# Projection and gate logits in one stage by Strassen's identities, gates kept in DRAM, output product by the same identities

**Profile.** How to read it: one execution, slowest core, us unless ns; L and a number is a source line. 1 busy time by engine, 2 the same in 40 slices (tenths; PEclk the granted TensorE clock), 3 DMA queues, 4 the chain that set the end, 5 groups by cost and what they waited for, 6 DMA issues and landing times. The chain is left out here.

```text
span 4426.5 us, 77342 instructions
## 1 busy us (share of the span) xinstructions
PE 3979.1 (90%) x30131; PEld 2433.4 (55%) x30131; DVE 1634.9 (37%) x3198; ACT 1231.0 (28%) x2251; POOL 521.4 (12%) x777
## 2 busy tenths in 40 slices
PE   5999999987769999589885999998699999999799
PEld 3555555544436666456554777777355555555444
DVE  3002333215556666366664666664011111111100
ACT  3002222113335445255553455544000000000000
POOL 0000000000001111355541111121000000000000
PEclk9999999999979999799997999998799999999999
DMA  3121222122231221211111111111410101100133
GB/s 93 58 78 47 85 81 81 68 74 62 64 95 31 52 52 29 59 39 47 42 42 44 32 44 39 47 25 27 147 31 24 31 14 31 31 24 24 71 115 97
DMA packets 304718, 240.93 MB, mean 54 GB/s; under 512 B 89382, under 2 KB 274604, under 8 KB 295724
## 3 DMA queue, kind: packets, MB, share of 16 engines
q1 hardware_dynamic: 288700, 197.83, 15.5%
q0 software_dynamic: 13424, 38.87, 2.7%
q10 hardware_dynamic: 2304, 0.26, 0.0%
HBM read 155.41 MB, written 81.48 MB: 54 GB/s over the span
## 5 line engine op out<-in xcount | busy, mean ns | idle before, releaser
L325 PE MATMUL z_acc<-hT,z_wt 128*128 128x424 f32 (+1 forms) x2320 | 826.0, 519 | 5.5 <-DMA z_wt<-in_w_in 5.5
L2469 PE MATMUL m_gp<-hT,m_wg 128*128 128x424 f32 (+1 forms) x1920 | 702.9, 519 | 35.3 <-DMA m_wg<-in_w_oa 35.3
L325 PEld LDWEIGHTS z_acc<-hT,z_wt 128*128 128x128 f32 x2320 | 441.9, 191 | 388.5 <-issue 388.5
L2469 PEld LDWEIGHTS m_gp<-hT,m_wg 128*128 128x128 f32 x1920 | 365.9, 191 | 352.7 <-issue 352.7
L2475 PE MATMUL m_op<-m_o,m_wg 128*128 128x424 f32 (+1 forms) x960 | 359.9, 518 | 0.0
L2487 ACT ACTIVATE m_sg<-m_gp 128x424 f32<-128x424 f32 (+1 forms) x120 | 62.6, 522 | 994.8 <-PE m_gp L2469 994.8
L970 PE MATMUL a_S<-a_kh,a_qb 96*128 96x512 f32 (+3 forms) x640 | 283.8, 538 | 24.1 <-DMA a_kh<-kT 14.9
L1297 PE MATMUL s_kn<-s_wuk,s_ckT 128*128 128x512 f32 x528 | 292.5, 636 | 5.9 <-ACT s_sq L1375 5.0
L2475 PEld LDWEIGHTS m_op<-m_o,m_wg 128*128 128x128 f32 x960 | 182.4, 190 | 157.9 <-issue 157.9
L2500 DVE SCALAR_TENSOR_TENSOR m_sg<-m_sg,m_op 128x424 f32<-128x424 f32 (+1 forms) x80 | 47.5, 594 | 587.5 <-PE m_op L2475 587.5
L2554 PE MATMUL y_acc<-y_wo,y_mb 128*128 128x512 f32 (+1 forms) x544 | 235.3, 595 | 22.9 <-DMA y_mb<-mT 22.9
(11 more groups left out here) (370 smaller groups left out, 5737.1 us busy)
## 6 DMA issues: line engine op xcount, KB each, us to landing
zT<-z_xm SPq DMA_DIRECT2D x17, 1056.0 KB, 4.0
s_ck<-in_cache_ckv SPq DMA_DIRECT2D x256, 64.0 KB, 1.8
z_wt<-in_w_in SPq DMA_DIRECT2D x29, 512.0 KB, 4.0
zT<-z_st SPq DMA_DIRECT2D x12, 1056.5 KB, 6.1
r_xs<-zT SPq DMA_DIRECT2D x48, 256.0 KB, 3.3
m_wg<-in_w_in SPq DMA_DIRECT2D x24, 512.0 KB, 4.0
mT<-m_macc POOLq DMA_DIRECT2D x8, 1056.0 KB, 5.5
n_xin<-in_x_prompt SPq DMA_DIRECT2D x16, 512.0 KB, 3.2
```

Source lines behind the costliest of these rows:

```text
L325: last = nc.tensor.matmul(acc[c][:, 0:tn], wt[:, u, k], hT[:, k, t0:t0 + tn], start=(k == 0), stop=(k == KD - 1))
L2469: last = nc.tensor.matmul(gp[i % 2][:, 0:tn], wg[:, k, q], hT[:, q, t0:t0 + tn], start=(q == 0), stop=(q == KD - 1))
```

**Timings so far.**

- median of 3 runs: 4427.19 us
- the profiled execution: its own time: 4427.99 us
- its span: 4426.5 us
- TensorE (PE) busy: 3979.1 us, 90%
- VectorE (DVE) busy: 1634.9 us, 37%
- ScalarE (ACT) busy: 1231.0 us, 28%
- GpSimd (POOL) busy: 521.4 us, 12%
- mean granted TensorE clock: 0.956
- DMA: 240.93 MB, mean 54 GB/s

**Computes.**

```
h = rms_norm(x, norm_g)
z = h @ w_in                     # 1024 x 7200
a_x, a_g, b_s, b_g, c_q, c_kv, c_pe, c_g, gate_logits = split(z)
o_a = rg_lru(causal_conv(a_x)) * silu(a_g)
o_b = rwkv7_mix(token_shift(b_s)) * silu(b_g)
o_c = attend(queries(c_q), rms_norm(c_kv), c_pe) * silu(c_g)
g_a, g_b, g_c = split(sigmoid(gate_logits))        # 3 x 1024 columns
merged = g_a * (o_a @ w_oa) + g_b * (o_b @ w_ob) + g_c * (o_c @ w_oc)
y = x + merged @ w_out
```

**Change tried.**

**The paired stage** (`trunk_phase`). 53 column tiles instead of 29: the 24 tiles of gate logits are taken here too, and stored, after a tanh, to a new array gT in DRAM. One tile (28) is computed alone, as before but in chunks of 352 tokens. The other 52 go in 26 pairs. A pair of tiles is a product of 2x2 blocks (2 column tiles, 2 halves of 512 features, 2 halves of 1056 tokens), which is done with 7 block products instead of 8; each is 4 feature tiles x 3 chunks of 352 tokens, 12 products of TensorE. VectorE makes five sums of weights for each pair, and once at the start five sums of blocks of hT. The first two block products are copied out by ScalarE, each to two places; the other five are added or subtracted by VectorE, 8 operations of 128x1056. PSUM has two slots for block products. The LRU branch runs in 20 steps of up to 512 tokens, one in each pair from the 6th on. The code of the stage is written out, without loops.

**The order.** The norm phase is followed by the prep phase, whose weights POOL loads during the norm phase, and then by the paired stage, whose first weights SP loads during the prep phase. The wait for the 25 small outputs goes from the end of the prep phase to the end of the prompt attention.

**The merge** no longer computes gate logits: it reads gT, 3 x 1056 KB for each n. hT is no longer kept. oaT and ocT are loaded by SP in the RWKV phase (behind the first frame's loads), obT by POOL in the merge.

**The output product.** 8 pairs of token blocks, each pair with 7 block products of 4 products x 512 columns, instead of 8; five sums of weights at the start (three on VectorE, two on GpSimd), five sums of mT blocks a pair, and 12 VectorE operations of 128x512 a pair, where two blocks took 4. The last 64 tokens are done as before. The result is written over x.

The diff, cut:

```diff
+            @block.gpsimd
+            def _(g):
+                latents.load_prep(g, A)
...
+HALF = TT // 2
+CH3 = HALF // 3
+GATES = 3 * D // P
+SINGLE = 28
+PAIRED = [(n, n + 4) for n in range(4)] + [(n, n + 1) for n in range(8, 28, 2)] + [(n, n + 1) for n in range(29, 53, 2)]
...
+LRU_PART = [512, 512, 512, 512, NS]
+LRU_STEPS = [(n, c) for n in range(4) for c in range(5)]
+LRU_FROM = 6
...
+    ORDER = (3, 4, 2, 5, 1, 7, 6)
+    SUMS = (2, 5, 1, 7, 6)
+    WSUM = {2: (1, 0, 1, 1, ALU.add), 5: (0, 0, 0, 1, ALU.add), 1: (0, 0, 1, 1, ALU.add),
+            7: (0, 1, 1, 1, ALU.subtract), 6: (1, 0, 0, 0, ALU.subtract)}
+    ADDS = {2: ((1, 0, 1), (1, 1, -1)), 5: ((0, 1, 1), (0, 0, -1)), 1: ((1, 1, 1), (0, 0, 1)), 7: ((0, 0, 1),), 6: ((1, 1, 1),)}
...
+                for q in range(NQ + 1):
+                    if q:
+                        store(q - 1, 0)
+                        if q < NQ:
+                            sp.wait_ge(prod, first(q) + 2)
+                            sp.wait_ge(w_r, 5 * q)
+                            ahead.load_pair(sp, A, q + 1)
+                        if len(tiles(q - 1)) > 1:
+                            store(q - 1, 1)
...
+                for q in range(1, NQ + 1):
+                    pe.wait_ge(ahead.w_in, 32 * q)
+                    for at, m in enumerate(ORDER):
+                        free(q, at)
+                        if m in SUMS:
+                            pe.wait_ge(w_r, 5 * (q - 1) + SUMS.index(m) + 1)
+                        if q == 1 and m in H_AT:
+                            pe.wait_ge(h_r, H_AT[m])
+                        w = ws[:, SUMS.index(m)] if m in SUMS else wt[:, 0, 0:KH] if m == 3 else wt[:, 1, KH:]
+                        slot = (first(q) + at) % 2
+                        for i in range(3):
+                            for k in range(KH):
+                                last = nc.tensor.matmul(acc[slot][:, i, 0:CH3], w[:, k], HB[m][:, k, i * CH3:(i + 1) * CH3], start=(k == 0), stop=(k == KH - 1))
+                        last.then_inc(prod, 1)
+                        if m == 2 and q in STEP:
+                            lru(STEP[q])
...
+                for q in range(1, NQ + 1):
+                    both = tile_kind(tiles(q - 1)[-1]) == "gate"
+                    mix(q - 1, 0)
+                    if both:
+                        mix(q - 1, 1)
+                    copies(q, 0)
+                    if q in STEP:
+                        lru_conv(STEP[q])
+                    copies(q, 1)
+                    if not both:
+                        mix(q - 1, 1)
+                    if q in STEP:
+                        lru_gates(STEP[q])
+                        lru_root(STEP[q])
...
+                tt(hx[:, 1], B(0, 0), B(0, 1), ALU.add).then_inc(h_r, 1)
+                tt(hx[:, 2], B(1, 0), B(1, 1), ALU.add).then_inc(h_r, 1)
+                tt(hx[:, 0], B(0, 0), B(1, 1), ALU.add).then_inc(h_r, 1)
+                v.wait_ge(prod, 1)
+                v.wait_ge(h_r, 3)
+                tt(B(0, 1), B(0, 1), B(1, 1), ALU.subtract).then_inc(h_r, 1)
+                for m in SUMS[:3]:
+                    weight_sum(1, m)
...
+                def adds(q, m):
+                    at = ORDER.index(m)
+                    v.wait_ge(prod, first(q) + at + 1)
+                    src = acc[(first(q) + at) % 2][:, :, 0:CH3]
+                    n = 8 * (q - 1) + UPTO[m] - len(ADDS[m])
+                    for r, c, sign in ADDS[m]:
+                        n += 1
+                        if (q, r, c) in done:
+                            v.wait_ge(took_v, done[q, r, c])
+                        else:
+                            v.wait_ge(took_a, 2 + 2 * (q - 1) + (1 if c else 2))
+                        y = half(q, r, c)
+                        tt(y, y, src, ALU.add if sign > 0 else ALU.subtract).then_inc(took_v, 1)
+                        done[q, r, c] = n
+                    weight_sum(q + 1, m)
...
+                for q in range(1, NQ + 1):
+                    both = tile_kind(tiles(q - 1)[-1]) == "gate"
+                    mix(q - 1, 0)
+                    if q in STEP:
+                        lru_taps(STEP[q])
+                    if both:
+                        adds(q, 2)
+                    else:
+                        mix(q - 1, 1)
+                        adds(q, 2)
+                    if q in STEP:
+                        lru_drive(STEP[q])
+                    adds(q, 5)
+                    adds(q, 1)
+                    if q in STEP:
+                        lru_scan(STEP[q])
+                    adds(q, 7)
+                    adds(q, 6)
...
+                branches.load(sp, oaT, ocT)
...
+                loads(0)
+                sp.wait_ge(prod, 5)
+                loads(1)
+                for n in range(KD):
+                    sp.wait_ge(m_r, 10 * (n + 1))
+                    sp.dma_start(mT[n], macc[:, n % 2]).then_inc(stored[n % 2], 16)
+                    if n + 2 < KD:
+                        loads(n + 2)
...
+                g.dma_start(ob[:], obT.rearrange("n p t -> p n t")).then_inc(b_in, 16)
...
+                            last = nc.tensor.matmul(acc[x % 8][:, 0:tn], wb[:, n % 2, k, q], o[k][:, q, t0:t0 + tn], start=(q == 0), stop=(q == 3))
...
+                        nc.vector.scalar_tensor_tensor(out=out, in0=sg[:, u, k, t0:t0 + tn], scalar=1.0, in1=acc[x % 8][:, 0:tn],
+                                                       op0=ALU.add, op1=ALU.mult).then_inc(took, 1)
+                        if k:
+                            v.wait_ge(took, x + 1)
+                            nc.vector.tensor_tensor(m, m, out, ALU.add).then_inc(m_r, 1)
...
+    ORDER = (2, 5, 1, 4, 3, 7, 6)
+    USES = {2: ((1, 0, 1), (1, 1, -1)), 5: ((0, 0, -1), (0, 1, 1)), 1: ((0, 0, 1), (1, 1, 1)), 4: ((0, 0, 1), (1, 0, 1)),
...
+                load_m(0)
+                for q in (0, 3, 1, 2):
+                    r, c = q // 2, q % 2
+                    sp.dma_start(B(r, c), A["w_out"][0, r * W:(r + 1) * W, c * W:(c + 1) * W].rearrange("(k p) n -> p k n", p=P)).then_inc(wo_in[q], 16)
+                load_x(0)
+                load_m(1)
+                load_x(1)
...
+                        for k in range(KH):
+                            last = nc.tensor.matmul(acc[at][:], left(i, m, k), right(m, k), start=(k == 0), stop=(k == KH - 1))
+                        last.then_inc(y_pe, 1)
...
+                for m in (7, 6):
+                    at, r0, c0, r1, c1, op = WSUM[m]
+                    for q in (2 * r0 + c0, 2 * r1 + c1):
+                        g.wait_ge(wo_in[q], 16)
+                    g.wait_ge(w_r, WORD.index(m))
+                    g.tensor_tensor(ws[:, at], B(r0, c0), B(r1, c1), op).then_inc(w_r, 1)
...
+                            stt(out=y, in0=acc[at][:], scalar=0.5 * sign, in1=y, op0=ALU.mult, op1=ALU.add).then_inc(y_v, 1)
+                            n += 1
+                            done[r, c] = n
+                        if at in (2, 3, 4) and i + 1 < PAIRS_:
+                            token_sums(i + 1, ((2, 5), (1, 7), (6,))[at - 2])
...
-        norm_phase(nc, A, hT, ident)
-        outs = ctx.enter_context(nc.semaphore("outs"))
-        with ExitStack() as first:
-            later = Later(nc, first, outs)
-            trunk_phase(nc, A, O, hT, ident, zT, oaT, later)
-            prep_phase(nc, A, O, hT, ident, qT, kT, v_d, later)
-        prompt_attention_phase(nc, A, ident, zT, qT, kT, v_d, ocT)
+        later = Later(nc, ctx)
+        with ExitStack() as front:
+            hT = front.enter_context(nc.sbuf_tensor("hT", [P, KD, TT], F32))
+            ahead = Ahead(nc, front)
+            with ExitStack() as first:
+                latents = Latents(nc, first)
+                norm_phase(nc, A, hT, ident, latents)
+                prep_phase(nc, A, O, hT, ident, qT, kT, v_d, latents, ahead)
+            trunk_phase(nc, A, O, hT, ident, zT, gT, oaT, later, ahead)
+        prompt_attention_phase(nc, A, ident, zT, qT, kT, v_d, ocT, later.outs)
         sample_attention_phase(nc, A, O, ident, zT, qT, ocT)
-        rwkv_phase(nc, A, O, ident, zT, obT)
-        merge_phase(nc, A, hT, oaT, obT, ocT, mT)
-        out_phase(nc, A, O, mT, outs)
+        with ExitStack() as back:
+            branches = Branches(nc, back)
+            rwkv_phase(nc, A, O, ident, zT, obT, oaT, ocT, branches)
+            merge_phase(nc, A, gT, obT, mT, branches)
+        out_phase(nc, A, O, mT, later.outs)
```

More of the change, by code:

```diff
@@ new lines, in full, with half @@
+        def full(q, r):
+            return (took_a, 2) if q == 0 else (took_v, 8 * (q - 1) + 7 + r)
+        def half(q, r, c):
+            t0 = 1 + c * HALF
+            return st[:, buf(q, r), t0:t0 + HALF].rearrange("p (c n) -> p c n", c=3)
+        ALL = [(q, r, n) for q in range(NQ + 1) for r, n in enumerate(tiles(q))]
+        mixed = [n for _, _, n in ALL if tile_kind(n) in ("shift", "silu")]
+        shifted = [n for n in mixed if tile_kind(n) == "shift"]
```

(37 more changed lines are left out.)

781 lines of the change are left out of this document (442 added, 339 removed).

**Estimate beforehand.** TensorE's passes were taken to bound trunk, merge and output phase. Terms -211.9 - 5.2 + 3 - 2.7 + 6.8 + 4 - 17.6 - 2.4 - 0.6 = -226.6 on 4426.5 gave 4199.9, forecast 4201 us, range 4165 to 4265.

**Effect.** Change in run time: -5.2%.

The changed kernel took **4193.48 us** (median of 4 runs, 4184.93 to 4199.62); beside it the kernel before took 4424.29 us (4 runs, 4418.01 to 4429.64). The ratio is 0.9477, 95% interval 0.9454 to 0.95. The profiled execution took 4190.19 us.

The account below looks back on a forecast made before the run.

Parts of the forecast that it names:

- as laid out: Paired stage: one pair's timeline, with the tightest spare time 4.5 us, on VectorE at the third block product.
- Rivals A: Paired stage: handing over between engines costs a wait of 3 us in each of 26 pairs, 4279 us; chance 0.15.
- B: Paired stage: PSUM slots freed far too late in every pair; no gain from 8.7 us a pair, 4461 at 10; chance 0.03.
- +3: Norm phase: GpSimd's 4 MB of loads beside it slow the x loads, 0 to 12 us, taken as 3 us longer.
- ±16: Prep phase: unchanged on average, but its rhythm can shift by 1 us a block, 16 us either way.
- +6.8: Gaps around prep and attention's start: 6.8 us longer, with the barrier 20 us after the paired stage.
- the prep start: From norm phase to prep's first product: 5.5 us of weight load becomes 2.8 in all, 2.7 us less.
- RWKV start, +4: RWKV phase: second frame's inputs queue behind two 4224 KB loads and come late, 4 us longer (0 to 14).
- Merge start, -17.6: Last RWKV store to merge's first product: weights wait beside one 4224 KB load only, 12 us plus 0.7 of issue; 17.6 us less.
- Its 14: Merge start by the skill's rule of queues alternating by packets: 14 us, 2 more than the 12 taken.
- Output phase, -30.5: Output phase: start and first two token blocks 2.4 us less, fewer passes 27.5 less, tail 0.6 less.
- Rival D: Output product: its loads or the first two token blocks' sums eat the 30 us gain, 4231 us; chance 0.07.

Follow-up runs that it names:

- two stages: Paired stage of the changed kernel, 1352.1 us, and of the changed kernel with 8 plain block products a pair, 1536.6 us (whole 4386.55 us).
- first pair: First profiled executions of the kernel before (4427.99 us) and the changed kernel (4190.19 us), compared stage by stage; in the output-phase bullet, the first two token blocks instead.
- second execution: The changed kernel, unchanged, profiled a second time: 4205.73 us.
- the two pairs: Two comparisons of the unchanged kernel before and changed kernel, each profiled twice: 4427.99 against 4190.19 us, then 4434.84 against 4205.73 us.
- the experiment: The changed kernel with the output phase of the kernel before: 4238.41 us, that phase 257.9 us against 223.5.
- second pair's: The kernel before and the changed kernel, both unchanged, profiled a second time: 4434.84 and 4205.73 us.

**Why the prediction was right, and where not.**

- **What bounds it.** Right. TensorE was busy for 100.0% of the paired stage, forecast over 99% and 1350 to 1360 us; measured 1351.8. A pass of 352 columns is 0.2957 us by the difference of two stages, forecast 0.295 from a line through passes of 422.4 and 512. (By its own figures the 26 pairs save 186.2 us, not 185.7: rounding.) The weight load stayed at 0.190.
- **What must fit beside it.** Right. The additions take 1.252 us (forecast 1.25), ScalarE's copies 1.048 (1.05), weight sums 0.684 (0.69), the hT sums 4.56 (4.6). The tightest spare time is 4.5 us as laid out. Rivals A and B did not come true: TensorE waited for nobody in the stage. Their price was too low, though: it counted the wait alone, and 10.1 us of delay cost 7.2 us a pair where the wait alone gives 4.45; the rest is passes at half clock behind it. At that one measured factor of 1.6, rival B's break-even of 8.7 us a pair is an estimated 5.4 us of wait, and with 4.5 to 5.7 us of spare time it lies 10 to 11 us behind the layout, not the 13 that it named.
- **Norm, prep, gaps.** +3 stood for +2.2 and +6.4, and over all twelve executions of changed kernels it was +2.2 to +6.8, seven of them +6.0 and more: mis-sized by some 3 us, and the low first pair was luck. Part of it lies in the first microseconds, where GpSimd issues its loads: in the second execution the first tile of x was used at 9.68 us instead of 7.66. Prep varied by 5.7 us between executions (314.8 to 320.5), inside its ±16. The gaps came at +6.6 for +6.8. The 2.9 us of the prep start is right.
- **Attention.** Forecast as untouched; 2.1 to 3.8 us longer in sample attention, cause open.
- **RWKV start, +4.** The delay was there (5 to 6 us at the second frame) and the term was wrong: the step that failed is that a late second frame moves the end. The ten phases with the delay lasted 734.4 us on average, the four without it (two of them of the kernel before) 734.5 to 738.6, so no cost shows. The phase varies by 14 us, TensorE's granted clock with it, a variation that the forecast's range had given to prep alone.
- **Merge start, -17.6.** Mis-sized: the first product came 17.7 us after the first issue, not 12.7. The rate was near (361 GB/s measured for 373), the bytes were not: the forecast counted 5.12 MB, and took less than their 13.7 us, but 6.39 MB moved by the first product, 17.1 us at the forecast's rate, since 1.28 MB of the gate tiles had come too, a load that the prediction put at nothing. (In the units of its 4.33 MB the three loads of the kernel before are 13.0 MB, not 12.7; nothing hangs on it.) The Trainium skill (DMA: Bandwidth & Descriptors, Queues, rings and completion order) has a DMA engine alternate between queues by packets, and the estimate by it was 14. The trace agrees in that the short rows of the weights, in SP's queue, were in only with the long ones of obT, in GpSimd's: obT landed at 3617.9, w_ob at 3618.2. Its 14 was nearer to 17.7 than the forecast's 12, and too low as well, for the same bytes.
- **Output phase, -30.5.** Better by 4.2 and 5.9 us. The products gave 26.6 and 28.3 in the two pairs and 27.9 in the experiment, for 27.5. The first product came 8.7 us after the barrier's first issue, forecast 9.8. What failed is "the first pair ends 38.1 us after the barrier": it ended at 35.1 (4001.6 less 3966.5), as w_out's last quarter was in at 17 us (VectorE's sums at 3983.46), forecast 20, and TensorE waited for none of the sums; that is 3.0 of the 4.2. Rival D is false, by the experiment with the output phase of before.
- The Trainium skill's rule of a shared port (SBUF — State Buffer, SBUF: two separate sides) was kept out of the sum, and by it the total would have been 5 us more. The trace agrees: the two VectorE sums ended half a us behind a GpSimd sum each, 5.4 us late in all. But the delay fell on VectorE and in its spare time, and cost nothing. GpSimd's two took 4.52 and 4.75 us, and the forecast had each at 5.
- **The sum.** 4201 for 4193.48 and 4195.14 (medians of four and five). That it came so near is partly luck: the first pair's -9.6 in RWKV is an execution's, and with the second pair's +0.7 in its place the first pair's other large errors are +3.4 (attention), -3.3 (RWKV start), +5.4 (merge start) and -4.2 (output), which nearly cancel.

**What to carry to other kernels.**

Where TensorE is busy for a whole stage, an identity that takes an eighth of its products away takes nearly an eighth of the time away (here 184.5 of 1536.6 us), if each addition is laid out against the time at which its PSUM slot is wanted; the engine's average load says little, and the check is a delay put in on purpose (3.6 us here cost nothing, 10.1 cost 7.2). Price a recurring wait of TensorE with the slow passes behind it, here 1.6 times its length. Count every load in flight beside the one that a phase waits for, and put that one first in a queue, with the large ones behind it in the same queue: this gave 13 us here for moving one line.

**What the runs showed that was not expected.**

- A wait in a fully busy stage, 3.9 us in the pair looked at and 5.6 at most, was followed by passes at half speed, 0.58 instead of 0.296 us a pass for some 5 us in the pair looked at; the granted clock of the stage fell from 1.00 to 0.94.
- The same RWKV code lasts 728.6 to 742.4 us from one execution to the next, with TensorE's granted clock at 0.95 to 0.93 and the other engines' busy time equal to 0.4 us. Differences of under 15 us between single executions have to be read stage by stage, and here even within one.
- 768 KB of weights took 17 us beside a 4224 KB load of another queue, and under 4.7 us ahead of it in the same queue.
- VectorE's two sums of 512 columns took 6.66 us beside GpSimd's, which took 4.52 and 4.75 us. GpSimd's second was 0.23 us longer than its first; VectorE was held for 5.4 us.
